# Second attention block: heads in pairs on half of TensorE's rows and columns, probabilities scaled by GpSimd

### What is the reference?

```python
y = rmsnorm(h, norm_mix_g) @ w_in
q = partial_rotary(y[..., 0:512].reshape(B, S, 8, 64))
k = partial_rotary(y[..., 512:1024].reshape(B, S, 8, 64))
v = y[..., 1024:1536].reshape(B, S, 8, 64)
att = dilated_sliding_attention(q, k, v).reshape(B, S, 512)
#   for every head: softmax(q k^T / 8 + log(windows that hold the pair)) v
conv = conformer_conv(...)            # gate, 31 taps along the tokens, layernorm, silu
h = h + concatenate([att, conv]) @ w_out
```

### Which lines change?

Heads are worked on in pairs p_ (heads 2 p_ and 2 p_ + 1). The transposed q is stored once (`qT`), and each score matmul uses the 64 rows of its own head, at row 0 or 64 of the array. The values swap operands: v (64 columns) is the stationary one, at column 0 or 64 of the array, and the transposed probabilities are moving, 512 columns; a pair's output comes with features on the partitions, so that its own transposes fall away. The division by the row sums moves from the output to the probabilities, by GpSimd, ahead of their transposes. Probabilities have four buffers instead of two, transposed probabilities two instead of one, and VectorE evicts one in four of them. Scores have banks 0 to 3, the rest banks 4 to 6. Of the first pair's scores a quarter is made ahead of the last block of the v projection. The taps are put in at other places: ten after the first pair's maxima, ten after its evictions.

```diff
@@ TensorE
-            def att_scores(h):
-                for i in range(TT):
-                    ps = take("misc", ("as", h, i), at_max[h, i])
...
-                    te.matmul(ps[:, :], qz[h % 2][:, h // 2, i * P:(i + 1) * P], kT[:, h // 2, :], start=True, stop=True).then_inc(*at_s.up((h, i)))
+            def att_scores(p_, i, which="score"):
+                for h in (2 * p_, 2 * p_ + 1):
+                    r0 = 64 * (h % 2)
+                    ps = take(which, ("as", h, i), at_max[h, i])
+                    pe.wait_ge(*k_out.all)
+                    te.matmul(ps[:, :], qT[r0:r0 + 64, p_, i * P:(i + 1) * P], kT[r0:r0 + 64, p_, :], start=True, stop=True, tile_position=(r0, 0)).then_inc(*at_s.up((h, i)))
+            def turn_probs(h):
+                pe.wait_ge(*at_pn[h, TT - 1])
+                for j in range(TT):
+                    transpose(("p", h, j), [probs4[h % 4][i][:, j * P:(j + 1) * P] for i in range(TT)], pT_act[h, j] if j < TT - 1 else pT_dve[h])
+            def att_values(p_):
+                ps = take("misc", ("av", p_), o_ls[p_])
...
+                for j in range(TT):
+                    for h in (2 * p_, 2 * p_ + 1):
+                        r0 = 64 * (h % 2)
+                        last = te.matmul(ps[r0:r0 + 64, :], v2[:, j, h * 64:(h + 1) * 64], probT[h % 2][:, j, :], start=(j == 0), stop=(j == TT - 1), tile_position=(0, r0))
+                last.then_inc(*at_v.up(p_))
...
                     if (c, g) == (2, 4):
-                        att_scores(0)
...
+                        att_scores(0, 0, "misc")
+            turn["score"] = 3
+            for i in range(1, TT):
+                att_scores(0, i)
+            for i in range(TT):
+                att_scores(1, i)
+            for p_ in range(AT):
+                turn_probs(2 * p_)
+                turn_probs(2 * p_ + 1)
+                if p_ + 2 < AT:
+                    att_scores(p_ + 2, 0)
+                    att_scores(p_ + 2, 1)
+                if p_ == 3:
+                    pe.wait_ge(*cn_set.all)
+                    for f in range(AT):
+                        transpose(("cn", f), [c_tok[:, t, f * P:(f + 1) * P] for t in range(TT)], cn_sv[f])
+                att_values(p_)
+                if p_ == 1:
...
+                if p_ + 2 < AT:
+                    att_scores(p_ + 2, 2)
+                    att_scores(p_ + 2, 3)
@@ ScalarE
+            for i in range(1, TT):
+                exps(0, i)
+            for p_ in range(AT):
+                evictions = [(h, j) for h in (2 * p_, 2 * p_ + 1) for j in range(TT - 1)]
+                for i in range(TT):
+                    if p_ + 1 < AT:
+                        exps(p_ + 1, i)
+                    if i == 0 and p_ > 0:
+                        values_hi(p_ - 1)
...
+                    if i < TT - 1:
+                        for h, j in evictions[2 * i:2 * i + 2]:
+                            probs_out(h, j)
+                if p_ == 2:
                     act_root("cv", TT, 0, 5)
...
@@ VectorE
+            maxima(0, 0)
+            for i in range(1, TT):
+                maxima(0, i)
+                reciprocals(0, i - 1)
+            some_taps(10)
+            reciprocals(0, TT - 1)
+            for p_ in range(AT):
                 for i in range(TT):
+                    if p_ + 1 < AT:
+                        maxima(p_ + 1, i)
+                        if i > 0:
+                            reciprocals(p_ + 1, i - 1)
+                    if i == 0 and p_ > 0:
+                        values_lo(p_ - 1)
+                    if i == 1:
+                        probs_out(2 * p_)
+                probs_out(2 * p_ + 1)
+                if p_ + 1 < AT:
+                    reciprocals(p_ + 1, TT - 1)
+                if p_ == 0:
+                    some_taps(10)
...
@@ GpSimd
-            gp_.memset(qz[0][64:P, :, :], 0.0).then_inc(*pool.step())
-            pool.settle().memset(qz[1][0:64, :, :], 0.0).then_inc(*qz_zero.up())
+            pool_low_to(INDEX["qkv", 2, KD - 2] + 2)
+            for p_ in range(AT):
+                for i in range(TT):
+                    pool.wait_ge(*rd_set[p_, i])
+                    for h in (2 * p_, 2 * p_ + 1):
+                        gp_.tensor_scalar(probs4[h % 4][i], probs4[h % 4][i], att_rd(h, i), None, ALU.mult).then_inc(*at_pn.up((h, i)))
             pool_low_to(len(ORDER))
```

More of the change, by code:

```diff
@@ L301, in build @@
         kT = part(aa, 6144, AT, S)
-        qz = [part(aa, 8192 + 2048 * i, AT, S) for i in range(2)]
+        qT = part(aa, 8192, AT, S)
         rope = part(aa, 12288, 2, TT, H2 * 8)
@@ L306, in build @@
         cacc = part(aa, 17016, AT, S)
-        probs2 = [part(aa, 19064 + 2048 * i, TT, S) for i in range(2)]
         r_diag, r_row = part(aa, 19064, TT, P), aa[:, 23160:23160 + S]
+        probs4 = [[aa[:, at_ + S * i:at_ + S * (i + 1)] for i in range(TT)] for at_ in (19064, 21112, 10240)]
+        probs4.append([grow[:, 0:S], grow[:, S:2 * S], aa[:, 12288:12288 + S], r_row])
         rt = scr[:, 0:2, :].rearrange("p a b -> p (a b)").rearrange("p (n t h c) -> p n t h c", n=4, t=TT, h=H2)
-        probT, o_tok = qk_tok[1], qk_tok[0]
+        probT = [qk_tok[1], qk_tok[0]]
         c_tok = part(aa, 14848, TT, DA)
@@ L333, in build, with pair_at, att_mx, att_den @@
         c_act = sm[:, 7, 0:KD]
-        mx2 = [sm[:, i, 0:TT] for i in range(2)]
-        den2 = [sm[:, 2 + i, 0:TT] for i in range(2)]
-        rd2 = sm[:, 4, 0:TT]
+        def pair_at(h, i):
+            return 8 * (h // 2 % 2) + 2 * i + h % 2
+        def att_mx(h, i):
+            return sm[:, 0, pair_at(h, i):pair_at(h, i) + 1]
+        def att_den(h, i, n=1):
+            return sm[:, 1, pair_at(h, i):pair_at(h, i) + n]
+        def att_rd(h, i, n=1):
+            return sm[:, 2, pair_at(h, i):pair_at(h, i) + n]
         x_mx = [sm[:, h % 2, 4 * (h // 2):4 * (h // 2) + TT] for h in range(XH)]
@@ L481, in build @@
         HI = [(h, i) for h in range(H1) for i in range(TT)]
-        H2I = [(h, i) for h in range(H2) for i in range(TT)]
+        H2I = [(2 * p_ + s_, i) for p_ in range(AT) for i in range(TT) for s_ in range(2)]
         CTT = [(c, t) for c in range(2) for t in range(TT)]
@@ L576, in build @@
         xv_out = signal("xv_out", [(c, t) for c in range(2) for t in range(MT)])
-        qz_zero, up_zero = signal("qz_zero", 1), signal("upad_zero", 1)
+        up_zero = signal("upad_zero", 1)
         r_diag_set, r_row_out = signal("r_diag_set", TT), signal("r_row_out", 1)
@@ L583, in build @@
         q_out, k_out = signal("q_out", AT), signal("k_out", AT)
-        at_max, at_neg, at_p = (signal(n, H2I) for n in ("att_max", "att_neg", "att_p"))
-        pT_out = signal("pT_out", H2I)
-        o_out = signal("o_out", H2)
+        at_max, at_neg, at_p, at_pn = (signal(n, H2I) for n in ("att_max", "att_neg", "att_p", "att_p_normed"))
+        rd_set = signal("att_rd_set", [(p_, i) for p_ in range(AT) for i in range(TT)])
+        pT_act = signal("pT_out_by_act", [(h, j) for h in range(H2) for j in range(TT - 1)])
+        pT_dve = signal("pT_out_by_dve", H2)
         o_hs, o_ls = signal("o_hi_set", AT), signal("o_lo_set", AT)
@@ L599, in build @@
         bank_at, freed, sums_free, taps_free = {}, [None] * 8, {}, []
-        turn = {"acc": 0, "misc": 0}
+        turn = {"acc": 0, "misc": 0, "score": 0}
         XV_BANKS = [(0, 4), (1, 5)]
-        ring = {"acc": [0, 1, 2, 3], "misc": [4, 5, 6, 7]}
+        ring = {"acc": [0, 1, 2, 3], "misc": [4, 5, 6, 7], "score": [0, 1, 2, 3]}
         def take(which, key, free):
@@ L1070, in turn_rotated @@
                     transpose(("rot", n, f), [qk_tok[n][:, t, f * P:(f + 1) * P] for t in range(TT)], (q_out, k_out)[n][f])
-            def att_scores(h):
-                for i in range(TT):
-                    ps = take("misc", ("as", h, i), at_max[h, i])
+            def att_scores(p_, i, which="score"):
+                for h in (2 * p_, 2 * p_ + 1):
+                    r0 = 64 * (h % 2)
+                    ps = take(which, ("as", h, i), at_max[h, i])
                     pe.wait_ge(*k_out.all)
-                    te.matmul(ps[:, :], qz[h % 2][:, h // 2, i * P:(i + 1) * P], kT[:, h // 2, :], start=True, stop=True).then_inc(*at_s.up((h, i)))
-            def turn_output(f):
-                pe.wait_ge(*o_out[2 * f + 1])
-                transpose(("o", f), [o_tok[:, t, f * P:(f + 1) * P] for t in range(TT)], o_ls[f])
+                    te.matmul(ps[:, :], qT[r0:r0 + 64, p_, i * P:(i + 1) * P], kT[r0:r0 + 64, p_, :], start=True, stop=True, tile_position=(r0, 0)).then_inc(*at_s.up((h, i)))
[5 more added lines that the diff above has]
+                ps = take("misc", ("av", p_), o_ls[p_])
+                pe.wait_ge(*qkv_out.all)
+                pe.wait_ge(*pT_act[2 * p_ + 1, TT - 2])
+                pe.wait_ge(*pT_dve[2 * p_ + 1])
+                for j in range(TT):
[3 more added lines that the diff above has]
+                last.then_inc(*at_v.up(p_))
             for c in range(3):
```

(75 more changed lines are left out.)

### What did one profiled run look like?

How to read it: one execution, slowest core, us unless ns; L and a number is a source line. 1 busy time by engine, 2 the same in 40 slices (tenths; PEclk the granted TensorE clock), 3 DMA queues, 4 the chain that set the end, 5 groups by cost and what they waited for, 6 DMA issues and landing times.

```text
span 1604.7 us, 19156 instructions
## 1 busy us (share of the span) xinstructions
PE 1574.8 (98%) x7560; PEld 1289.5 (80%) x7560; DVE 753.8 (47%) x1333; ACT 637.3 (40%) x1145; POOL 680.4 (42%) x518
## 2 busy tenths in 40 slices
PE   7999999999997999999999999999999999999998
PEld 5788867788896888888888887778878888888886
DVE  5999424646586352133308799752442421012203
ACT  3543563453434332233322335672452442224322
POOL 1584233244543544444455464004314444444442
PEclk8999999999999999999999999999999999999999
DMA  9576522278533353333333432002212332333332
GB/s 316 131 114 148 132 79 79 65 224 289 196 92 118 107 171 124 98 101 92 97 123 102 137 105 89 5 14 79 80 39 84 102 103 99 99 93 92 105 94 78
DMA packets 221706, 180.31 MB, mean 112 GB/s; under 512 B 24232, under 2 KB 184360, under 8 KB 221488
## 3 DMA queue, kind: packets, MB, share of 16 engines
q1 hardware_dynamic: 214512, 167.00, 35.8%
q10 hardware_dynamic: 7104, 12.08, 2.2%
HBM read 172.49 MB, written 6.55 MB: 112 GB/s over the span
## 4 chain that ended last, share of the span: by engine, by line
PE 76%; DVE 4%; ACT 2%; POOL 0%; issue 0%; DMA 0%; DVEq 0%; ACTq 0%
PE bank L631 13%; PE bank L632 13%; PE bank L637 13%; PE bank L714 9%; PE bank L713 9%; PE bank L718 9%; PE bank L758 2%; PE bank L1105 1%; PE bank L1076 1%; PE bank L741 1%; PE bank L742 1%; PE bank L743 1%; PE bank L1162 1%; PE bank L967 1%; PE bank L1148 0%; PE bank L1149 0%
## 5 line engine op out<-in xcount | busy, mean ns | idle before, releaser
L2455 POOL TENSOR_TENSOR w_lo<-raw,w_hi 128x512 fp32r<-128x512 f32 (+1 forms) x484 | 646.6, 1360 | 871.6 <-ACT w_hi L1232 871.0
L1232 ACT ACTIVATE w_hi<-raw 128x512 fp32r<-128x512 f32 (+1 forms) x484 | 276.2, 620 | 336.5 <-PE bank L718 255.9
L631 PE MATMUL bank<-h_hi,w_hi 128*128 128x512 f32 x936 | 367.2, 392 | 0.0
L632 PE MATMUL bank<-h_lo,w_hi 128*128 128x512 f32 x936 | 364.3, 389 | 0.0
L637 PE MATMUL bank<-h_hi,w_lo 128*128 128x512 f32 x936 | 250.3, 389 | 0.0
L631 PEld LDWEIGHTS bank<-h_hi,w_hi 128*128 128x128 f32 x936 | 175.7, 188 | 39.0 <-issue 2.4
L632 PEld LDWEIGHTS bank<-h_lo,w_hi 128*128 128x128 f32 x936 | 175.7, 188 | 36.6 <-issue 0.7
L637 PEld LDWEIGHTS bank<-h_hi,w_lo 128*128 128x128 f32 x936 | 175.7, 188 | 36.6
L2282 DVE SCALAR_TENSOR_TENSOR bank<-att_area,cols,bank 128x512 f32<-128x512 f32 x116 | 87.6, 755 | 3.9
L713 PE MATMUL bank<-w_hi,u_hi 128*128 128x512 f32 x224 | 87.1, 389 | 0.0
L714 PE MATMUL bank<-w_hi,u_lo 128*128 128x512 f32 x224 | 87.1, 389 | 0.0
(11 more groups left out here) (439 smaller groups left out, 2639.9 us busy)
## 6 DMA issues: line engine op xcount, KB each, us to landing
raw<-in_w_in SPq DMA_DIRECT2D x57, 512.0 KB, 4.2
raw<-in_w_ffn_up SPq DMA_DIRECT2D x44, 512.0 KB, 3.9
raw<-in_w_up SPq DMA_DIRECT2D x32, 512.0 KB, 4.0
raw<-in_w_down SPq DMA_DIRECT2D x32, 512.0 KB, 3.7
ada_ring<-in_w_ada SPq DMA_DIRECT2D x24, 512.0 KB, 5.8
raw<-in_w_ffn_down SPq DMA_DIRECT2D x20, 512.0 KB, 3.7
raw<-in_w_s_glu SPq DMA_DIRECT2D x16, 256.0 KB, 3.1
raw<-in_w_mlstm_down SPq DMA_DIRECT2D x8, 512.0 KB, 6.7
```

The lines of the kernel that those rows point to most:

```text
L631: te.matmul(ps, wv[0][:, i, :], rh, start=(i == 0), stop=False)
L632: te.matmul(ps, wv[0][:, i, :], rl, start=False, stop=False)
L1232: sc.activation(W_HI[SLOT[key]][:, part_], raw[:, RAW_SLOT[key], part_], ACT.Copy).then_inc(*hi_set.up((key, n_)))
L2455: gp_.tensor_tensor(W_LO[s_][:, part_], raw[:, RAW_SLOT[key], part_], W_HI[s_][:, part_].bitcast(F32), ALU.subtract).then_inc(*lo_made.up( ...
```

### How long did it take before?

| | before |
|---|---|
| median of 3 runs (lowest to highest) | 1605.5 us (1602.49 to 1605.77) |
| the profiled execution's span | 1604.7 us |
| TensorE matmul busy | 1574.8 us, 98% of the span |
| VectorE busy | 753.8 us, 47% |
| ScalarE busy | 637.3 us, 40% |
| GpSimd busy | 680.4 us, 42% |
| mean granted TensorE clock | 0.992 of full speed |

### What happened to the run time?

Change in run time: +0.56%.

| | before | after |
|---|---|---|
| median of 4 runs (lowest to highest) | 1603.99 us (1601.66 to 1605.77) | 1613.32 us (1611.94 to 1614.25) |
| the profiled execution's span | 1604.7 us | 1610.7 us |
| TensorE matmul busy | 1574.8 us | 1563.3 us |
| GpSimd busy | 680.4 us | 727.8 us |
| mean granted TensorE clock | 0.992 | 0.981 |

The ratio is 1.0056 with a 95% interval of 1.0042 to 1.0071: the kernel became slower by 9.3 us by the medians, although TensorE has less to do.

What follows compares the result with a forecast made beforehand. TensorE was taken as the limit where the change acts, but waiting after it: first transposes near 1024 us plus 59 us of pairs end the stage 3 us late; 1605.5 + 3 + 1 gives about 1609 us, range 1595 to 1620.

Steps and rivals of the forecast that it cites:

- steps of the pairs: From the first transposes at 1024 us, pairs stepped through at about 21, 14, 10 and 14 us, ending the stage at 1083.
- Side by side: A pair's two score or value matmuls run together on different array rows or columns, halving both: 27 us saved, otherwise nothing.
- The start: Behind the projections, VectorE's six maxima (5 us), ten taps (8) and GpSimd's last scalings put first transposes 18 us late.
- GpSimd's last two scalings: Ahead of the first transposes, after VectorE's reciprocal: about 1.3 us each, priced by the nearest operation.
- small waits: Unspecified small waits, added to the stage's 3 us of lateness: about 1 us.
- The other side: Pairs 0 and 3 overlap better by 12 us together: stage ends near 1071 us, kernel at about 1597 us.

### Why was the prediction right in its direction, and what was mis-sized?

Predicted were 1609 us, with a range of 1595 to 1620, about 4 us more than the kernel before; measured were 1613.3 us, 9.3 us more. The main cause of the measured outcome is where the change puts twenty taps of the convolution on VectorE: ten between the first pair's maxima and the reciprocal that its last scalings wait for, ten between the first pair's evictions and the third pair's maxima. With the same taps moved into stretches in which VectorE waits anyway, and nothing else changed, the kernel took 1601.3 us instead of 1613.3: the whole loss and 3 to 4 us more. The prediction named both places and set them against the saving; so its direction was right by its mechanism. What it priced too low are the steps of the pairs.

- **Side by side.** That the two matmuls of a pair run at the same time was the first doubt, and a saving of 27 us hung on it. They do: eight records of scores took 1.99 us where they took 3.60, the values of two heads 3.65 where they took 7.36. But the 27 us hold at full clock and without waits. In the stage (from the transposes of q to the output projection, 98.3 us before and 107.9 after) TensorE's busy time fell only from 96.0 to 83.8 us, and it was no longer what the stage waits for.
- **The start.** The first transposes were put 18 us behind the projections: 5 us for six maxima, 8 for ten taps, 1.3 each for GpSimd's last two scalings. These terms make 15.6 us; the other 2.4 stand there without a reason. Measured were 18.9 us: 1.2 until the first of these maxima, 5.0 for the maxima, 7.8 for the taps, 0.8 until a score bank came free, and 4.2 for scores of the second pair, which stand ahead of the transposes in TensorE's order and had no term. The two scalings ended before these scores did; with the scaling left out altogether the wait stayed, and the kernel took 1611.4 us. So the size of the start came out right in part by luck.
- **An omission.** Since only a quarter of the first pair's scores is now made ahead of the last projection block, the projections end earlier, 21.4 us behind the transposes of q instead of 24.1. These 2.7 us were left out of the sum.
- **The steps of the pairs: the term that was mis-sized.** From each pair's first transposes to the next pair's, and from the last pair's to the output projection, the prediction put 21, 14, 10 and 14 us, 59 together; measured were 23.0, 16.6, 12.3 and 15.7, 67.6 together. With the start and the omission this gives the loss. Before, the stretch from the first transposes to the output projection took 74.23 us, and 18.90 + 67.60 - 74.23 - 2.73 = 9.54 us, where the prediction had 18 + 59 - 74 = 3 us and 1 for small waits.
- **Where the missing 8.6 us went.** About half is TensorE's clock. The prediction took its prices from rows at full clock and had no term for a lower one; behind the gaps the granted clock was 0.50 and sixteen transposes took 3.67 us instead of 2.00. With matmuls of no use put into the gaps the clock stayed at 1.00, the four steps shrank to 63.2 us and the kernel took 1608.9 us. Of the other 4.2 us 2.3 lie in the third pair, which ends with a wait for GpSimd's scalings, put at 1.3 us each and measured at 1.57: with the scaling left out this step took 10.4 us instead of 12.3, though the step behind it then took 0.4 more. The first two steps stay 1.1 us each above what they were put at even at full clock; no run shows why.
- **Luck.** The omitted 2.7 us took part of the missing 8.6 back, and the sum began at 1605.5 us for the kernel before, which has 1604.0 in four runs. So the time came nearer (4 us off) than the loss (about 4 us predicted, 9.3 measured).
- **The other side.** A kernel 12 us better by overlap in the first and the last pair was named as the strongest way to a gain. The overlap that was missing was in the start (18.9 us, 13.9 with the taps moved) and in the first pair (23.0, then 15.1); the last pair stayed between 15 and 16.

Where the rest of the expected gain went: with the taps moved only 3 to 4 of the 27 us show. The stage is then a chain through four engines, from scores to maxima, exponentials, scalings, transposes, evictions and values, and no engine is full: in its 95.2 us TensorE was busy for 80.7, at a mean clock of 0.95, VectorE for 72.1, ScalarE for 60.0 and GpSimd for 57.2. Leaving GpSimd's scaling out as well gave 1597.3 us, some 3 us more. In that kernel's chain of waits from the projections' end to the output projection (71.0 us) TensorE has 30.9 us, VectorE 20.5 and ScalarE 17.8. That it is this alternation, and not one engine, that holds the rest back is read from the chain; no run shows it by an edit. That an order with all of the first pair's scores ahead of the projections' end would win more was not tried.

### What carries over to other kernels?

When a change takes the load off the engine that bounds a stage, work that was free on other engines ceases to be free: look for every filler on them (here convolution taps of 0.78 us each) and move it to where its own engine waits in the new order, before judging the change. Read the new order from the waits of both sides: TensorE stood for 7.6 and 5.8 us while VectorE worked off its taps, and VectorE stood for 4.5, 3.6 and 5.5 us with nothing to do at other times. And price what follows a new gap at the clock that the gap leaves, not at that of the old profile.

### What did the runs show of the hardware?

TensorE's granted clock was 1.00 in this stage before the change and fell to 0.50, that is 1.2 instead of 2.4 GHz, behind the two long gaps that the change opens (7.58 and 5.81 us without a matmul). Rows of the changed kernel, with the length of the window, the busy us and count of TensorE's matmuls, its weight loads, VectorE, ScalarE and GpSimd, then the granted clock, and the DMA's share and GB/s:

```profile
1012.00:1014.70 2.70, 0.00 (x0) 0.00 (x0) 2.63 (x6) 0.00 (x0) 0.83 (x2) 0.50 0.00 0
...
1035.50:1042.00 6.50, 5.71 (x9) 2.04 (x9) 3.19 (x12) 2.09 (x5) 1.75 (x2) 0.50 0.00 0
1042.00:1046.00 4.00, 4.00 (x21) 4.00 (x20) 0.33 (x1) 2.64 (x7) 1.36 (x1) 0.51 0.02 4
1046.00:1050.00 4.00, 3.76 (x23) 2.28 (x21) 3.86 (x16) 3.75 (x9) 1.89 (x2) 1.00 0.00 2
...
1075.00:1079.50 4.50, 4.50 (x23) 4.50 (x22) 0.69 (x1) 2.39 (x4) 0.00 (x0) 0.50 0.02 4
```

In these windows of the changed kernel it is 0.50 at the end of the first gap, where TensorE did nothing, and it stays there after the second gap through scores and the transposes behind them, until 1046 us, where it comes back to 1.00. It is 0.50 once more in the last pair (last row), behind two shorter waits of 1.84 and 2.42 us. The Trainium skill ("TensorE: Matmul & The Clock Gate", "What's actually happening") has it that the throttled clock is the default and that activity lifts it. The trace agrees in that the clock fell where TensorE stood still and rose while it worked.

GpSimd took longer for the operation with one tensor input, 1572 ns for 128x512 with a factor for each partition, than for the subtraction of two tensors of the same size, 1302 ns. This was not expected: the prediction had taken its price from the latter as the nearest operation.
